# One modulation half-section from ScalarE and GpSimd to TensorE, in 32-column strips

## The edit

The last 16 `w_ada` pieces become 8 groups of 2, one group at each of the attention's items 7 to 14. For each group TensorE runs four float32 matmuls with 128 x 32 weights (one column of `c`, repeated 32 times) and 512 columns of the piece; each of the four writes its own 32 partitions of one bank, and the groups add up in it. At item 15 ScalarE copies the bank, a new task sums and turns it with four small matmuls against a constant (`C_PICK`), and VectorE adds the bias at the start of the output projection. The scaling on ScalarE, the sums on GpSimd and `last_sums` go. The pieces stand right behind the compression MLP's weights in the stream, and the larger set of slots opens from those weights on. Some attention tasks move by one or two items and to other banks. Apart from this, `fill` issues four bf16 products of 128 columns where it had one of 512 columns, and no longer waits for an operand that VectorE copied from `x`.

```diff
-C_ID, C_M1, C_M2, C_N1, C_N2, C_END = 0, 128, 136, 144, 145, 146
+C_ID, C_M1, C_M2, C_N1, C_N2, C_PICK, C_END = 0, 128, 136, 144, 145, 146, 148
...
-POOL_ADA = ADA - 1
-POOL_FIRST = PER * POOL_ADA
-POOL_EARLY = POOL_FIRST + 14
+PE_HALVES = 1
+PE_FIRST = PER * (ADA - PE_HALVES)
...
+UNITS_AT = {1: (0, 1, 2), 2: (3, 4, 5), 3: (6, 7), 4: (8, 9, 10), 5: (11, 12, 13), 6: (14, 15)}
+SPLIT_AT = {UNIT_CMP + u + HL: item for item, units in UNITS_AT.items() for u in units}
+ADA_AT = {7: (0,), 8: (1,), 9: (2,), 10: (3,), 11: (4,), 12: (5,), 13: (6,), 14: (7,)}
+KEPT_AT = {15: 0}
+GROUP_AT = {g: item for item, groups in ADA_AT.items() for g in groups}
...
-    for n in range(LATE_FROM, UNIT_END):
-        if n < UNIT_CMP:
-            due = min(max(pieces * cost[n - LATE_FROM] // cost[-1] - (n - LATE_FROM + 1), given), len(left))
-            out += left[given:due]
-            given = due
-        out.append(("w", n))
-        if n == UNIT_OUT + AHEAD:
-            out += [("ada", a) for a in range(POOL_FIRST, PER * ADA)]
-    return out
+    for n in range(LATE_FROM, UNIT_CMP):
+        due = min(max(pieces * cost[n - LATE_FROM] // cost[-1] - (n - LATE_FROM + 1), given), len(left))
+        out += left[given:due] + [("w", n)]
+        given = due
+    wanted = [(SPLIT_AT.get(n, 0), 0, ("w", n)) for n in range(UNIT_CMP, UNIT_OUT + HL)]
+    wanted += [(GROUP_AT[(a - PE_FIRST) // 2], 1, ("ada", a)) for a in range(PE_FIRST, PER * ADA)]
+    return out + [piece for _, _, piece in sorted(wanted)] + [("w", n) for n in range(UNIT_OUT + HL, UNIT_END)]
...
-GROW = PLACE["w", UNIT_OUT]
+GROW = PLACE["w", UNIT_CMP]
 LAST_IN = {LATE[c]: UNIT_UP + 8 * (c + 1) for c in LATE_CHUNKS}
-ITEMS = FOX + 2 * NSA
-UNITS_AT = {1: (0, 1, 2), 2: (3, 4, 5), 3: (6, 7), 4: (8, 9, 10), 5: (11, 12, 13), 6: (14, 15)}
-SCALED_AT = 10
-FREE_FROM = {4: KCV_SLOTS, 5: Q_SLOTS, 8: (*FK_SLOTS, LATE[6], *(LATE[c] for c in (8, 9, 10, 11))), 11: FV_SLOTS,
-             12: (LATE[15], LATE[14]), 13: (LATE[7], LATE[12], LATE[13]), 14: KRAW_SLOTS}
+FREE_FROM = {4: KCV_SLOTS, 5: Q_SLOTS, 8: (*FK_SLOTS, LATE[6], *(LATE[c] for c in (8, 9, 10, 11))), 11: (LATE[15], *FV_SLOTS),
+             13: (LATE[14], LATE[12], LATE[13]), 14: (LATE[7],), 16: KRAW_SLOTS}
...
-PROJECT_LIMIT = min(GROW, load_limit(behind(UNIT_CMP - 1 + AHEAD)))
+PROJECT_LIMIT = next(i for i in range(GROW, len(STREAM)) if SLOT[i] >= R or spent_at(BEFORE[i]) >= 0)
...
+    base[:, C_PICK:C_PICK + 2] = p == np.array([[0, 32]])
+    base[:, C_PICK:C_PICK + 2] += p == np.array([[64, 96]])
...
-def scale_late(nc, act, s, first, last):
-
-    for a in range(first, last):
-        i, k = PLACE["ada", a], a % PER
-        landed(act, s, i)
-        nc.scalar.activation(s.slots[SLOT[i]], s.slots[SLOT[i]], ACT.Copy, scale=s.c_col[:, 3, k:k + 1]).then_inc(s.late_scaled, 1)
-
-
-def accumulate_late(nc, pool, s, first, last):
-
-    for a in range(first, last):
-        j, k = divmod(a - POOL_FIRST, PER)
-        piece, acc = s.slots[SLOT[PLACE["ada", a]]], s.acc_late[:, j]
-        pool.wait_ge(s.late_scaled, a - POOL_FIRST + 1)
-        if k == 0:
-            nc.gpsimd.tensor_copy(acc, piece).then_inc(s.pool_used, 1)
-        else:
-            pool.wait_ge(s.pool_used, a - POOL_FIRST)
-            nc.gpsimd.tensor_tensor(acc, acc, piece, ALU.add).then_inc(s.pool_used, 1)
...
+def add_biases(nc, dve, s):
+
+    for h in range(PE_HALVES):
+        q, half = divmod(7 - PE_HALVES + h, 2)
+        b = (2 + q) * KT + 8 * half
+        shape = lambda v: v.rearrange("p (c t) -> p c t", c=2)
+        nc.vector.tensor_tensor(shape(s.late[:, q, 8 * half:8 * half + 8]), s.ada_sums[:, h].rearrange("p (t c) -> p c t", c=2),
+                                shape(s.cols[:, 0, b:b + 8]), ALU.add).then_inc(s.mod_read, 1)
...
-def last_sums(nc, pe, s):
-
-    pe.wait_ge(s.pool_used, PER)
-    for t in range(8):
-        mm = nc.tensor.matmul(s.mb[2][:, t:t + 1], s.acc_late[:, 0, t * P:(t + 1) * P], s.ones[:, 0:1], start=True, stop=True)
-    mm.then_inc(s.mod_sums, 1)
+def column_group(nc, pe, s, g):
+
+    half, q = divmod(g, 8)
+    if q == 0 and half:
+        pe.wait_ge(s.columns_kept, half)
+    for e in range(2):
+        a = PE_FIRST + PER * half + 2 * q + e
+        i = PLACE["ada", a]
+        landed(pe, s, i)
+        c_k = s.c_col[:, 3, a % PER:a % PER + 1].broadcast_to([P, 32])
+        for c in range(2):
+            j = 32 * (2 * e + c)
+            mm = nc.tensor.matmul(s.mb[3][j:j + 32, :], c_k, s.slots[SLOT[i]][:, c * 512:(c + 1) * 512], start=q == 0, stop=q == 7)
+    mm.then_inc(s.columns_used, 1)
+
+
+def keep_columns(nc, act, s, half):
+
+    act.wait_ge(s.columns_used, 8 * half + 8)
+    nc.scalar.activation(s.ada_rows, s.mb[3][:, :], ACT.Copy).then_inc(s.columns_kept, 1)
...
 def fill(nc, s, count):
 
-    a = s.w_hi[:, HL - 1]
-    for _ in range(count):
-        nc.tensor.matmul(s.mb[3][:, :], a[:, 0:P], a[:, 512:1024], start=True, stop=True)
+    eye = s.ident_bf[:, :]
+    for _ in range(4 * count):
+        nc.tensor.matmul(s.mb[3][:, 0:P], eye, eye, start=True, stop=True)
...
-            pe.wait_ge(warm_set, 1)
+            pe.wait_ge(scaled, 1)
...
-            dve.wait_ge(x_in[0], 16)
-            nc.vector.tensor_copy(s.w_hi[:, HL - 1], xT[0][:, 0:2, :].rearrange("p k t -> p (k t)")).then_inc(warm_set, 1)
...
+                 ("keys", 3), ("ada", 0), ("cmp_probs", 0), ("cmp_probs", 1)]
...
-            accumulate_late(nc, pool, s, POOL_FIRST, POOL_EARLY)
...
+                elif kind == "ada":
+                    pe.wait_ge(s.columns_kept, i + 1)
+                    for c in range(4):
+                        mm = nc.tensor.matmul(bank[:, 2 * c:2 * c + 2], s.ada_rows[:, c * P:(c + 1) * P], s.base[:, C_PICK:C_PICK + 2],
+                                              start=True, stop=True)
...
+                for g in ADA_AT.get(i, ()):
+                    column_group(nc, pe, s, g)
...
-                if i in SCALE_AT:
-                    scale_late(nc, act, s, POOL_FIRST + i - SCALE_AT[0], POOL_FIRST + i - SCALE_AT[0] + 1)
+                if i in KEPT_AT:
+                    keep_columns(nc, act, s, KEPT_AT[i])
...
-            last_sums(nc, pe, s)
...
-                    if i < PER * ADA - POOL_EARLY:
-                        scale_late(nc, act, s, POOL_EARLY + i, POOL_EARLY + i + 1)
...
-            accumulate_late(nc, pool, s, POOL_EARLY, PER * ADA)
```

More of the change, by code:

```diff
@@ L112 @@
 LATE_FROM = SECOND + 6
+ITEMS = FOX + 2 * NSA
+UNITS_AT = {1: (0, 1, 2), 2: (3, 4, 5), 3: (6, 7), 4: (8, 9, 10), 5: (11, 12, 13), 6: (14, 15)}
[3 more added lines that the diff above has]
+GROUP_AT = {g: item for item, groups in ADA_AT.items() for g in groups}
 def weight_stream():
@@ L124, in weight_stream @@
             out += [("ada", pieces[x]) for x in range(lo, hi)] + [("w", n)]
-    left = [("ada", a) for a in range(PER * ADA1, POOL_FIRST)]
+    left = [("ada", a) for a in range(PER * ADA1, PE_FIRST)]
     cost = list(itertools.accumulate(unit_cost(unit) for unit in ORDER[LATE_FROM:]))
@@ L188, in spent_at @@
     if kind == "ada":
[L189 to L194, removed]
+        return GROUP_AT[(x - PE_FIRST) // 2] if x >= PE_FIRST else i / len(STREAM) - 1
+    if x < UNIT_CMP + AHEAD:
+        return i / len(STREAM) - 1
+    if x < UNIT_OUT + HL:
+        return SPLIT_AT.get(x, 0)
+    return ITEMS + 4 + x - UNIT_OUT - HL
 def ring():
@@ L315, in lay_out @@
         late = own_first(ada[:, :, 2:6], e, 3).reshape(KT, P, 8, HALF)[:, :, 0:7].transpose(2, 0, 1, 3).reshape(7 * KT, P, PIECE)
-        late = np.concatenate([turned(late[KT * h:KT * h + KT].reshape(D, HALF)).reshape(KT, P, PIECE) for h in range(6)]
-                              + [late[6 * KT:]], 0)
+        late = np.concatenate([turned(late[KT * h:KT * h + KT].reshape(D, HALF)).reshape(KT, P, PIECE) for h in range(7 - PE_HALVES)]
+                              + [late[(7 - PE_HALVES) * KT:]], 0)
         rows1 = np.concatenate([b_ada[0:2].reshape(32, P), own_first(b_ada[2:6], e, 1).reshape(64, P),
@@ L351, in load_pieces @@
             before, y = STREAM[BEFORE[i]]
-            if before == "ada" and y >= POOL_FIRST:
-                sp.wait_ge(s.pool_used, y - POOL_FIRST + 1)
+            if before == "ada" and y >= PE_FIRST:
+                sp.wait_ge(s.columns_used, (y - PE_FIRST) // 2 + 1)
             else:
@@ L422, in late_half @@
     nc.vector.tensor_tensor(s.late[:, q, 8 * half:8 * half + 8], v[:, 0, :], s.cols[:, 0, b:b + 8], ALU.add).then_inc(s.late_set, 1)
-def last_half(nc, dve, s):
-    dve.wait_ge(s.mod_sums, 1)
-    nc.vector.tensor_tensor(s.late[:, 3, 0:8], s.mb[2][:, 0:8], s.cols[:, 0, 5 * KT:5 * KT + 8], ALU.add).then_inc(s.mod_read, 1)
+def add_biases(nc, dve, s):
[5 more added lines that the diff above has]
+                                shape(s.cols[:, 0, b:b + 8]), ALU.add).then_inc(s.mod_read, 1)
 def vector_stream(nc, dve, s, first, last):
@@ L436, in vector_stream @@
             split_lo(nc, dve, s, x)
-        elif x < POOL_FIRST:
```

(57 more changed lines are left out.)

## The computation

```
mod = silu(c) @ w_ada + b_ada            # c: (1, 2048), w_ada: (2048, 12288)
shift1, scale1, gate1, shift2, scale2, gate2 = split(mod, 6)
h = rms_norm(x, norm1_g) * (1 + scale1) + shift1
proj = h @ w_in                          # queries, keys, values, gates
o = concat(fox_attention(...), nsa_attention(...))     # 8 + 8 heads
x = x + gate1 * (o @ w_out)
h = rms_norm(x, norm2_g) * (1 + scale2) + shift2
x = x + gate2 * (square(relu(h @ w_up)) @ w_down)      # (2048, 8192), (8192, 2048)
```

## The kernel as it stood

| what | value |
|---|---|
| time, median of 3 runs | 944.31 us (943.21 to 948.5) |
| profiled execution: its time, its slowest core's span | 950.6 us, 948.8 us |
| TensorE (PE) busy | 869.3 us, 92% |
| VectorE (DVE) busy | 784.5 us, 83% |
| ScalarE (ACT) busy | 514.5 us, 54% |
| GpSimd (POOL) busy | 120.3 us, 13% |
| read from HBM | 271.59 MB, 287 GB/s over the span |

### Profiler output for the unedited kernel

How to read it: one execution, slowest core, us unless ns; L and a number is a source line. 1 busy time by engine, 2 the same in 40 slices (tenths; PEclk the granted TensorE clock), 3 DMA queues, 4 the chain that set the end, 5 groups by cost and what they waited for, 6 DMA issues and landing times. The chain is left out here.

```text
span 948.8 us, 10616 instructions; the slowest of 8 cores (936.0 to 948.8 us)
## 1 busy us (share of the span) xinstructions
PE 869.3 (92%) x3724; PEld 674.3 (71%) x3724; DVE 784.5 (83%) x1052; ACT 514.5 (54%) x755; POOL 120.3 (13%) x79
## 2 busy tenths in 40 slices
PE   5888999999899899999687878899999999999997
PEld 3666888887777677778455656667677777777775
DVE  6879989888978687897788576788888888888887
ACT  5234332153533224443645666777777777777774
POOL 0000000000000000000594155210111111110000
PEclk9777788899999899999898889999999999999999
DMA  8999998999799989999356984896899898989990
GB/s 269 341 262 339 314 323 276 305 340 315 237 319 331 296 288 328 330 317 324 109 157 205 340 318 143 285 324 239 290 332 334 287 338 269 332 294 335 330 358 32
DMA packets 75318, 272.96 MB, mean 288 GB/s; under 512 B 8406, under 2 KB 9177, under 8 KB 74752
## 3 DMA queue, kind: packets, MB, share of 16 engines
q1 hardware_dynamic: 75168, 272.15, 86.7%
q0 software_dynamic: 96, 0.12, 0.0%
HBM read 271.59 MB, written 0.52 MB: 287 GB/s over the span
## 5 line engine op out<-in xcount | busy, mean ns | idle before, releaser
L372 ACT ACTIVATE w_hi<-w_raw 128x1024 fp32r<-128x1024 f32 x159 | 167.5, 1061 | 212.4 <-DMA w_raw<-in_weights 154.0
L378 DVE TENSOR_TENSOR w_lo<-w_raw,w_hi 128x1024 fp32r<-128x1024 f32 x159 | 205.2, 1301 | 71.5 <-ACT w_hi L372 69.5
L468 PE MATMUL product_bank<-w_hi,act_hi 128*128 128x512 f32 x384 | 160.0, 417 | 21.9 <-DVE w_lo L378 11.6
L388 DVE CUSTOM_DVE_ANT_0 w_raw<-w_raw,c_spread 128x1024 f32<-128x1024 f32 x145 | 172.7, 1220 | 2.9 <-DMA w_raw<-in_ada 2.7
L378 DVE TENSOR_TENSOR w_lo<-keys_values,w_hi 128x1024 fp32r<-128x1024 f32 x122 | 153.4, 1266 | 23.3 <-ACT w_hi L372 19.5
L469 PE MATMUL product_bank<-w_lo,act_hi 128*128 128x512 f32 x384 | 157.6, 410 | 0.0
L470 PE MATMUL product_bank<-w_hi,act_lo 128*128 128x512 f32 x384 | 157.3, 410 | 0.0
L372 ACT ACTIVATE w_hi<-keys_values 128x1024 fp32r<-128x1024 f32 x122 | 129.5, 1062 | 40.4 <-PE product_bank L470 40.3
L468 PE MATMUL product_bank<-w_hi,o_hi 128*128 128x512 f32 x320 | 134.0, 419 | 10.6 <-DVE w_lo L378 5.3
L470 PE MATMUL product_bank<-w_hi,o_lo 128*128 128x512 f32 x320 | 125.6, 393 | 0.0
L469 PE MATMUL product_bank<-w_lo,o_hi 128*128 128x512 f32 x320 | 125.2, 391 | 0.0
(11 more groups left out here) (257 smaller groups left out, 1230.0 us busy)
## 6 DMA issues: line engine op xcount, KB each, us to landing
w_raw<-in_weights SPq DMA_DIRECT2D x159, 512.0 KB, 6.7
w_raw<-in_ada SPq DMA_DIRECT2D x151, 512.0 KB, 7.0
keys_values<-in_weights SPq DMA_DIRECT2D x122, 512.0 KB, 6.3
late_place<-in_weights SPq DMA_DIRECT2D x44, 512.0 KB, 6.0
front_work<-in_ada SPq DMA_DIRECT2D x9, 512.0 KB, 8.0
keys_values<-in_ada SPq DMA_DIRECT2D x7, 512.0 KB, 9.3
keys_values<-in_x SPq DMA_DIRECT2D x3, 1024.0 KB, 10.7
act_slots<-in_ada SPq DMA_DIRECT2D x6, 512.0 KB, 19.8
```

Of the source, the lines that this page charges most:

```text
L372: nc.scalar.activation(s.w_hi[:, n % HL], s.slots[SLOT[i]], ACT.Copy).then_inc(s.w_hi_ready, 1)
L378: nc.vector.tensor_tensor(s.w_lo[:, n % HL], s.slots[SLOT[i]], s.w_hi[:, n % HL].bitcast(F32), ALU.subtract).then_inc(s.w_lo_ready, 1)
L388: nc.vector.tensor_tensor_reduce(s.slots[SLOT[i]], s.slots[SLOT[i]], s.c_bc[:, (a % 2) * PIECE:(a % 2 + 1) * PIECE], 1.0, 0.0, ALU.mult, A ...
L468: nc.tensor.matmul(out, a_hi, b_hi, start=start, stop=False)
```

## Expected

No engine was taken as full in the attention's second half, whose loop runs from engine to engine; TensorE bounds the MLP. 944.3 - 9 (VectorE's relief) + 3 (TensorE's new products) = 938 us, range 929 to 950.

## On the chip

Run time went down by 0.98%.

The kernel after takes 938.1 us (median of 20 runs); the kernel before, measured again beside it, 946.9 us. The ratio is 0.9902, with a 95% interval of 0.9881 to 0.9923: faster by 1.0%. All stages are cut at four events in each core's trace: the first product of the projection, the first transpose of the attention, the first product with `o_hi`, and the first operation of VectorE that uses `h_tmp`, which ends the output projection.

The account below looks back on a forecast made before the run.

Parts of the forecast that it names:

- the sum: Whole kernel: 944.3 us, minus 9 us from VectorE's relief, plus 3 us for TensorE's new products, gives 938 us.
- VectorE's relief: Second half of the attention: without GpSimd's additions VectorE loses about 15 us of delay, 9 us of it on the path.
- The strips: Attention: 32 added float32 matmuls at 0.43 us, 3.4 us of TensorE side by side, 13.8 us in turn; 3 us counted.
- The strongest way to the other side: Attention: products run one after the other on TensorE and VectorE's relief is off the path; +10 us, 954 us.
- The other part: Attention, in the slower case: VectorE's relief was off the path; that case was summed as +14 - 4 = +10 us.
- The MLP keeps its length: MLP behind the attention: TensorE is busy 242 of 249 us there, and its length does not change.
- The new dummy products: First 40 us of the kernel: replacing the dummy products changes the time by 0 us.

## Afterwards

### Why the prediction was right

The prediction was that the change makes the kernel faster, 938 us against 944.3, because VectorE is freed from GpSimd's additions in the attention and TensorE's new work costs less than that. Measured were 938.1 us against 946.9, ratio 0.9902 (0.9881 to 0.9923). The direction and the mechanism held. That 938 and 938.1 agree is luck: the sum started from 944.3 us, where the kernel before took 946.9 us when it was measured again, and it took off 6.3 us where the change took off 8.8 us.

**The main cause is the end of GpSimd's 2.35 us additions, which held up VectorE's normalisation of the probabilities.** With nothing but these additions cut to 8 columns, the kernel before lost 10.7 us of attention (135.7 to 125.0 us) and 2.8 us of output projection (62.3 to 59.5 us), at a ratio of 0.9875 (0.9826 to 0.9925). Slots that came free sooner are not the reason: in the second half of the attention no compute engine of the kernel before waits for a DMA. Where a normalisation starts while an addition runs, it ends 0.29 us after it: on core 3, 0.55 us become up to 2.21 us, and TensorE's transposes wait behind (1.37 us in one case). In the Trainium skill, the page "SBUF — State Buffer", section "Who interferes with whom", says that VectorE's `tensor_scalar` can take the port pair it shares with GpSimd, and that whichever of the two issues first keeps it for its whole instruction while the other blocks. The trace agrees: the normalisation's end follows the addition's by 0.29 us, and the additions, which began first, keep their 2.35 us. The converse, that load on GpSimd doesn't matter by itself, was measured too: 14 operations of 1.89 us put into the kernel after, released by ScalarE's copies of the transposes, lengthened two normalisations by 0.3 and 0.4 us and left the attention at 127.8 to 129.5 us (129.7 without them). Released by the exponentials instead, they lengthened two by 0.8 and 1.3 us, and the attention took 131.4 us in the median. So it is the phase that costs. That as many collisions as before would bring the full 10 us back into the kernel after was not shown.

Point by point:

- *VectorE's relief is 15 us, of which 9 on the path.* The mechanism held; both numbers were too small. With the additions cut, VectorE's operations on core 3 took 17.6 us less (14.1 in the attention, 3.5 in the output projection). The sum had left out two subtractions of the compressed softmax, 1.4 us, and a split of a weight piece beside an addition, 1.3 us. On the path it was 10.7 us in the attention and 2.8 us in the output projection, 13.5 us together: three quarters of VectorE's delay reach the path, not a bit over half.
- *The strips cost 3.4 us on TensorE if they run side by side, and 3 us on the path.* They do run side by side: 1.00 us for a group of four, and 3.55 us for the same four products written to one strip. But the price of one product was misread: a float32 matmul of 512 columns shows as two entries in the timeline, so the "x2" read as two matmuls of 0.43 us was one of 0.86 us. Eight groups take 8.0 us; with the products cut to 8 columns they take 1.4 us, and the attention gives back 4.6 us (129.7 to 125.1 us). In the Trainium skill, "TensorE: Matmul & The Clock Gate", section "Measured speedup vs the span model", gives a speedup of 2.38x for three column tiles. Four give 3.55 / 1.00 = 3.55x here.
- *The strongest way to the other side was strips that run one after the other.* With all strips written to the same 32 partitions they do run so: attention 145.8 us, 16.1 us more than with four strips, ratio 1.0124 (1.0022 to 1.0226). From the stages the kernel is then some 7 us slower than before; the ratio also holds an execution whose MLP, at a lower granted clock, took 12 us longer on two cores. Its price on TensorE had been put at 14 us, from the same misread entry; measured are 8 x 3.55 = 28.4 us. The other part, that VectorE's relief lies off the path, does not hold.
- *The MLP keeps its length.* It does: 294.5 to 294.7 us before, 294.7 to 295.2 us after.
- *The new dummy products in the first 40 us give nothing.* Put alone into the kernel before, they gave a ratio of 0.9991 (0.9960 to 1.0022), with an effect of up to 0.4% not excluded. With them the granted clock from 34 to 200 us was 0.93 to 0.98 of full speed on six of the eight cores, and 0.81 on two, where it had been 0.82 to 0.83 on all; in that stretch the DMA engines are busy 0.95 to 0.98 of the time (core 0).

The sum, with the measured terms: -10.7 + 4.6 = -6.1 us in the attention (measured 135.7 to 129.7 us in the medians) and -1.0 to -2.9 us in the output projection, which makes -7 to -9 us. Measured were -8.8 us in the medians, and the ratio's interval is -7.3 to -11.3 us. The two wrong sizes, 4.5 us too little won and 1.6 us too little paid, partly cancelled.

What stays open: why three of six cores of the kernel after need 61.0 to 61.3 us for the output projection and the others 59.4, and up to some 3 us that may lie in the projection, whose length scatters by some 12 us between the cores of one run. For the same reason the run with shortened strips showed its 4.6 us in the attention but not in the whole time (ratio 0.9914, 0.9884 to 0.9943).

### What to carry to other kernels

When a VectorE operation has a median well above its minimum, lay its start and end beside GpSimd's operations before moving work: if its end follows theirs, its delay is GpSimd's work, and most of it can sit on the path of a loop that passes from engine to engine (three quarters here). Cutting only the suspected operation to a few columns, with all waits kept, prices it in one run; look as well whether anything waited for the slots that this frees sooner. Products with 32 output rows are cheap on TensorE when the four of a group go to four different sets of 32 partitions (1.00 us here), and dear when they share one (3.55 us); count the timeline's entries per float32 matmul before pricing them.

### What the runs showed of the hardware that was not expected

- Even operations of 8 elements wait: a `tensor_scalar` on 128x8 took 2.33 us and a `tensor_tensor` 2.21 us beside additions of 2.35 us, in the timeline of core 3 of the kernel before:

```profile
555.14 2.37 POOL L410 TENSOR_TENSOR keys_values<-keys_values,w_raw 128x1024 f32<-128x1024 f32 x1
555.20 2.33 DVE L1447 TENSOR_SCALAR cmp_soft<-cmp_soft 128x8 f32<-128x8 f32 x1
...
557.65 2.34 POOL L410 TENSOR_TENSOR keys_values<-keys_values 128x1024 f32<-128x1024 f32 x1
557.80 2.21 DVE L1452 TENSOR_TENSOR cmp_soft<-cmp_soft,gates 128x8 f32<-128x8 f32 x1
```

- Not every operation of VectorE waits. Of those that began well inside an addition on that core, the eight `tensor_scalar` of one column took 0.14 to 0.15 us, the eight reciprocals 0.16 to 0.17 us and the three row maxima (`tensor_reduce` over 512 columns) 0.68 to 0.69 us, as they do where no addition runs. One of them:

```profile
570.92 2.35 POOL L410 TENSOR_TENSOR keys_values<-keys_values,w_raw 128x1024 f32<-128x1024 f32 x1 [2.08 <-ACT w_raw L397]
...
571.31 0.14 DVE L1407 TENSOR_SCALAR row_inv<-row_sum 128x1 f32<-128x1 f32 x1
```

- The kind of dummy product in the first 40 us went with another granted clock for the 160 us behind it, long after the last of them, on most cores: a mean of 0.82 to 0.83 of full speed on 14 of 16 with the old ones, of 0.89 to 0.98 on 42 of 48 with the new ones (the two levels are 1.2 and 2.4 GHz). How the one leads to the other is not shown.
- A GpSimd operation on 64 partitions and 1024 columns took 1.89 us, and on 128 partitions 2.35 us.
